# A hybrid transformer layer: the key product in three fp32r terms behind branch A, its tokens split in two parts, and query and value-gate weights loaded by whole megabytes

**Trace summary.** One profiled execution on the slowest core, in us unless ns is written; L12 is line 12 of the kernel. 1 busy time (PEld: TensorE's weight loads), 2 busy tenths in 40 slices (PEclk: granted clock), 3 DMA queues, 4 the chain that ended last, 5 costly groups with the idle time before them and its releaser, 6 DMA issues.

```text
span 265.4 us, 5195 instructions; the slowest of 8 cores (264.4 to 265.4 us)
## 1 busy us (share of the span) xinstructions
PE 258.4 (97%) x2090; PEld 249.2 (94%) x2090; DVE 157.6 (59%) x410; ACT 80.2 (30%) x141; POOL 6.5 (2%) x22
## 2 busy tenths in 40 slices
PE   8998999999999999999999999999999999999995
PEld 8887999999999999999999999999999999999993
DVE  1630699691344551421223368988888898888782
ACT  3364231720612513111111282234033223403400
POOL 0000000000300000000002200000000000000000
PEclk9999999999999999999999999999999999999999
DMA  5999999999998896789999998999999999991002
GB/s 156 301 309 341 328 333 348 242 309 348 343 331 282 280 265 238 278 255 282 330 338 344 322 321 264 317 315 349 324 336 346 338 333 332 323 340 75 0 2 79
DMA packets 18631, 74.97 MB, mean 282 GB/s; under 512 B 1584, under 2 KB 1840, under 8 KB 18608
## 3 DMA queue, kind: packets, MB, share of 16 engines
q1 hardware_dynamic: 18608, 74.64, 86.0%
HBM read 74.11 MB, written 0.52 MB: 281 GB/s over the span
## 4 chain that ended last, share of the span: by engine, by line
PE 86%; DMA 7%; DVE 3%; SPq 3%; issue 1%; ACT 0%
PE psum L831 68%; PE psum L994 12%; DMA ring<-in_w_a 7%; PE psum L888 3%; DVE split_lo L559 1%; SPq L367 1%; SPq L363 1%; DVE scratch L599 1%; PE psum L903 0%; PE psum L843 0%; PE psum L939 0%; PE psum L951 0%; ACT split_hi L492 0%; PE psum L917 0%; SPq L372 0%
## 5 line engine op out<-in xcount | busy, mean ns | idle before, releaser
L831 PEld LDWEIGHTS psum<-scratch,ring 128*128 128x128 f32 x704 | 81.7, 190 | 1.6
L831 PE MATMUL psum<-h,ring 128*128 128x130 f32 (+2 forms) x656 | 80.2, 278 | 1.9 <-DMA ring<-in_w_a 0.9
L831 PE MATMUL psum<-scratch,ring 128*128 128x130 f32 x704 | 82.0, 274 | 0.0
L831 PEld LDWEIGHTS psum<-h,ring 128*128 128x128 f32 x656 | 77.0, 191 | 3.2 <-DMA ring<-in_w_a 1.3
L565 DVE TENSOR_TENSOR split_lo<-ring,split_hi 128x2048 fp32r<-128x2048 f32 x11 | 25.1, 2284 | 0.0
L444 ACT ACTIVATE scratch<-psum,const_sb 128x130 f32<-128x130 f32 (+1 forms) x25 | 9.2, 373 | 51.0 <-PE psum L831 50.9
L748 DVE TENSOR_TENSOR scratch<-psum,scratch 128x130 f32<-128x130 f32 x16 | 4.7, 293 | 30.8 <-PE psum L831 30.3
L542 ACT ACTIVATE parts_hi<-scratch 128x128 fp32r<-128x128 f32 x22 | 6.8, 310 | 51.4 <-DVE scratch L803 51.4
L438 ACT ACTIVATE split_hi<-ring 128x2048 fp32r<-128x2048 f32 x11 | 20.9, 1897 | 0.0
L994 PE MATMUL psum<-split_hi,parts_hi 128*128 128x512 f32 x44 | 19.0, 432 | 0.0
L994 PE MATMUL psum<-split_lo,parts_hi 128*128 128x512 f32 x44 | 17.5, 398 | 0.0
(11 more groups left out here) (134 smaller groups left out, 271.5 us busy)
## 6 DMA issues: line engine op xcount, KB each, us to landing
ring<-in_w_up SPq DMA_DIRECT2D x22, 1024.0 KB, 10.9
ring<-in_w_down SPq DMA_DIRECT2D x11, 1024.0 KB, 11.4
ring<-in_w_a SPq DMA_DIRECT2D x6, 1024.0 KB, 21.7
ring<-in_w_ga SPq DMA_DIRECT2D x8, 768.0 KB, 19.3
ring<-in_w_gc SPq DMA_DIRECT2D x8, 768.0 KB, 6.5
ring<-in_w_gb SPq DMA_DIRECT2D x8, 768.0 KB, 5.6
ring<-in_w_out SPq DMA_DIRECT2D x4, 1024.0 KB, 9.3
ring<-in_w_kq SPq DMA_DIRECT2D x5, 512.0 KB, 8.9
```

The lines of the kernel that those rows point to most:

```text
L831: mm = pe.matmul(bank(z % 4, width), ring[:, n % RING, at + k * P:at + (k + 1) * P], moving[:, k, first:first + width], start=k == 0, stop ...
```

**Timings so far.**

| what | value |
|---|---|
| time, median of 2 runs | 268.15 us (267.87 to 268.43) |
| the profiled execution's own time | 267.35 us |
| its span on the slowest core (all cores) | 265.4 us (264.4 to 265.4) |
| granted TensorE clock, mean of a core | 0.998 to 1.000 |
| busy: TensorE / VectorE / ScalarE | 258.4 / 157.6 / 80.2 us |
| DMA engines, busy share and GB/s, 7 to 11 us | 1.01, 292 |
| the same, 11 to 15.6 us | 0.98, 295 |
| the same, 15.6 to 20 us | 0.99, 319 |
| the same, 20 to 25.5 us | 1.01, 340 |
| the same, 25.5 to 46 us | 0.99, 338 |
| TensorE's waits up to 75 us | 0.9 (first branch-A weights), 0.7 (u), 0.5 in two (q), 0.4 (`split_lo`) us |

**Task.**

```python
def hybrid_layer(x, ...):                       # x: (1, 1024, 1024) fp32
    h = rmsnorm(x, mix_norm_g)
    z = h @ w_in + b_in                         # w_in: 1024 x 6400
    a_b, a_c, a_h, q, k, v, s_u, s_v, gate = jnp.split(z, SPLIT_POINTS, axis=-1)
    y_a = a_b * causal_dwconv(a_c * a_h, conv_a_w)            # branch A, width 512
    y_b = sliding_window_attention(q, k, v, q_norm_g, k_norm_g, attn_sink)
    y_c = spatial_gating(jax.nn.gelu(s_u), jax.nn.gelu(s_v), sgu_norm_g, sgu_w, sgu_b)
    branches = jnp.stack([y_a, y_b, y_c], axis=2)
    proj = jnp.einsum('bsnc,ncd->bsnd', branches, w_branch)
    merged = jnp.sum(jax.nn.sigmoid(gate.reshape(B, S, 3, D)) * proj, axis=2)
    x = x + merged @ w_out
    hf = rmsnorm(x, ffn_norm_g)
    g, val = jnp.split(causal_dwconv(hf @ w_up, conv_f_w), 2, axis=-1)
    return x + (jax.nn.silu(g) * val) @ w_down
```

**Modification.** The key product moves from between branch A's second and third group to behind its last one, and is computed from the split copies in three fp32r terms, 24 matmuls of 256 columns. Its weights become piece 0 of six split pieces. `h` is split in two parts: own tokens as soon as they are there, the others later. Query tiles 2 and 3 and each pair of value-gate input tiles (the `u` tiles) load with one DMA of a megabyte and one semaphore; the two small loads of constants become one, and the older tokens load behind the first branch-A unit. The sum over the older tokens' squares stands behind branch A's third product, not its second. The sum over the key's squares goes into the middle of the value-gate product.

```diff
-STREAM = [("q", 0), ("q", 1), ("u", 0), ("u", 1)] + [("a", i) for i in range(3)] + [("k", 0)]
-STREAM += [("a", i) for i in range(3, 6)]
+STREAM = [("q", 0), ("q", 1), ("u", 0), ("u", 1)] + [("a", i) for i in range(6)] + [("k", 0)]
...
             if stage == "svv":
-                return split_done, min(2 * i + 2, SVV_PIECES)
+                return split_done, min(2 * i + 3, PIECES)
...
         def piece(i):
 
-            at = i % 2 * BLOCK
-            return slice(i * BLOCK, (i + 1) * BLOCK), ring[:, UNIT["svv", i // 2] % RING, at:at + BLOCK]
+            if i == 0:
+                return slice(5 * BLOCK, 6 * BLOCK), ring[:, UNIT["k", 0] % RING, 0:BLOCK]
+            at = (i - 1) % 2 * BLOCK
+            return slice((i - 1) * BLOCK, i * BLOCK), ring[:, UNIT["svv", (i - 1) // 2] % RING, at:at + BLOCK]
...
@@ SyncE
-                if stage == "k":
-                    dst, src = slot[:, 0:BLOCK], w_kq[0]
+                if stage == "q":
+                    dst, src = slot.rearrange("p (b n) -> p b n", b=2), w_kq[3:5].rearrange("b p n -> p b n")
+                elif stage == "k":
+                    sp.dma_start(piece(0)[1], w_kq[0]).then_inc(piece_in[0], 16)
+                    return
...
             sp.dma_start(xo_gains[:, :], x_own).then_inc(x_in, 16)
-            load_q(0, first_in[0])
+            load_q(0, first_in)
             load_q(1, unit_in[0])
-            sp.dma_start(const_sb[:, 0:C_HEADS], const[:, 0:C_HEADS]).then_inc(const_in, 16)
-            load_q(2, first_in[1])
-            load_q(3, unit_in[1])
-            load_u(0, first_in[2])
-            load_u(1, unit_in[2])
-            sp.dma_start(const_sb[:, C_HEADS:C_CONVF], const[:, C_HEADS:C_CONVF]).then_inc(heads_in, 16)
-            load_u(2, first_in[3])
-            load_u(3, unit_in[3])
+            load(1)
+            sp.dma_start(const_sb[:, 0:C_CONVF], const[:, 0:C_CONVF]).then_inc(const_in, 16)
+            for n in range(2, 5):
+                load(n)
             sp.dma_start(xp[:, :, :], x_prev).then_inc(xp_in, 16)
-            for n in range(4, len(STREAM)):
+            for n in range(5, len(STREAM)):
                 load(n)
...
@@ ScalarE
             for j in range(4):
                 bias_q(j)
+            act.wait_ge(h_ready, KD)
+            act.activation(h_hi[:, :, TP:FRAME], h[:, :, TP:FRAME], ACT.Copy).then_inc(h_split, 1)
...
             read_c(1)
-            act.wait_ge(h_ready, KD)
             act.wait_ge(hp_ready, KD)
-            act.activation(h_hi, h[:, :, :], ACT.Copy).then_inc(h_split, 1)
+            act.activation(h_hi[:, :, 0:TP], h[:, :, 0:TP], ACT.Copy).then_inc(h_split, 1)
+            read_c(2)
+            read_c(3)
+
+            def split_piece(i):
+                cols, at = piece(i)
+                act.wait_ge(piece_in[i], 16)
+                act.activation(split_hi[:, cols], at, ACT.Copy).then_inc(split_hi_done, 1)
+
+            for i in range(3):
+                split_piece(i)
             act.wait_ge(z_done, Z_K + 1)
             act.activation(k_sq, bank(Z_K % 4, FRAME), ACT.Square, bias=bias(Z_K, 0)).then_inc(k_squared, 1)
             read(Z_K, k_raw, ACT.Identity, BIAS_OF[Z_K], FRAME)
-            read_c(2)
+            for i in range(3, PIECES):
+                split_piece(i)
             act.wait_ge(k_summed, 1)
-            act.activation(rms_k, bank(4, FRAME), ACT.Sqrt, bias=eps[:, :], scale=1.0 / HD).then_inc(k_rooted, 1)
-            read_c(3)
-            for i in range(SVV_PIECES):
...
+            act.activation(rms_k, bank(3, FRAME), ACT.Sqrt, bias=eps[:, :], scale=1.0 / HD).then_inc(k_rooted, 1)
...
@@ VectorE
+            def split_h(tokens, nth):
+                dve.wait_ge(h_split, nth)
+                dve.tensor_tensor(h_lo[:, :, tokens], h[:, :, tokens], h_hi[:, :, tokens].bitcast(F32),
+                                  ALU.subtract).then_inc(h_split_lo, 1)
+
+            dve.wait_ge(h_ready, KD)
+            split_h(slice(TP, FRAME), 1)
...
             norm_q(3)
-            dve.wait_ge(h_split, 1)
-            dve.wait_ge(h_ready, KD)
             dve.wait_ge(hp_ready, KD)
-            dve.tensor_tensor(h_lo, h[:, :, :], h_hi.bitcast(F32), ALU.subtract).then_inc(h_split, 1)
+            split_h(slice(0, TP), 2)
             branch_a(2)
             split_piece(0)
             split_piece(1)
             branch_a(3)
+            for i in range(2, PIECES):
+                split_piece(i)
             norm_k()
-            for i in range(2, SVV_PIECES):
-                split_piece(i)
...
@@ TensorE
             for j in range(KB):
-                z = conv_z(j)
+                z = Z_A + 3 * j
                 from_h(z, WA)
                 from_h(z + 1, WA)
+                from_h(z + 2)
                 if j == 0:
                     pe.wait_ge(x_rooted, 1)
                     pe.wait_ge(x_added, 2 * (KD - 1))
                     sums(bank(5, TP), ones[:, :], xp_sq[:, 0, :]).then_inc(x_summed, 1)
-                from_h(z + 2)
-                if j == 1:
-                    product(Z_K, h, FRAME, ready=lambda k: (hp_ready, k + 1))
-                if j == 2:
-                    pe.wait_ge(k_squared, 1)
-                    sums(bank(4, FRAME), head_ones, k_sq).then_inc(k_summed, 1)
-
-
-            pe.wait_ge(h_split, 2)
+
+
+            pe.wait_ge(h_split_lo, 2)
+            pe.wait_ge(split_done, 1)
+            pe.wait_ge(*read_of(Z_K - 4))
+            for k in range(KD):
+                cols = slice(5 * BLOCK + k * P, 5 * BLOCK + (k + 1) * P)
+                for part, (a, w) in enumerate(((h_hi, split_hi), (h_hi, split_lo), (h_lo, split_hi))):
+                    mm = pe.matmul(bank(Z_K % 4, FRAME), w[:, cols], a[:, k, :], start=k == 0 and part == 0,
+                                   stop=k == KD - 1 and part == 2)
+            mm.then_inc(z_done, 1)
+
             pe.wait_ge(x_rooted, 2)
             pe.wait_ge(q_rooted, 1)
-            pe.wait_ge(k_rooted, 1)
             for k in range(KD):
-                pe.wait_ge(split_done, ((k + 1) * SVV - 1) // BLOCK + 1)
+                if k == KD // 2:
+                    pe.wait_ge(k_squared, 1)
+                    pe.wait_ge(*read_of(Z_K - 1))
+                    sums(bank(3, FRAME), head_ones, k_sq).then_inc(k_summed, 1)
+                pe.wait_ge(split_done, ((k + 1) * SVV - 1) // BLOCK + 2)
```

More of the change, by code:

```diff
@@ L56 @@
 N_CONST = C_IDENT + P
-Z_Q, Z_U, Z_A, Z_K, Z_A2, Z_GA, Z_GC, Z_GB, Z_OUT, Z_UP = 0, 4, 8, 14, 15, 21, 37, 53, 69, 77
+Z_Q, Z_U, Z_A, Z_K, Z_GA, Z_GC, Z_GB, Z_OUT, Z_UP = 0, 4, 8, 20, 21, 37, 53, 69, 77
 Z_END = Z_UP + 2 * FF_TILES
 BIAS_OF = {Z_K: 0, Z_Q: 1, Z_U: 5, Z_GC: 9, Z_A: 17, Z_GA: 29, Z_GB: 37}
-ACT_READS = list(range(Z_U, Z_A)) + [Z_A, Z_A + 3, Z_K, Z_A2, Z_A2 + 3] + list(range(Z_GA, Z_OUT, 2))
+ACT_READS = list(range(Z_U, Z_A)) + [Z_A + 3 * j for j in range(KB)] + [Z_K] + list(range(Z_GA, Z_OUT, 2))
 DVE_READS = [z for z in range(Z_END) if z not in ACT_READS]
@@ L80 @@
         STREAM += [("down", _r // 2)]
-SVV_PIECES = 5
+PIECES = 6
 UNIT = {name: n for n, name in enumerate(STREAM)}
 def unit_of(z):
-    for z0, stage in ((Z_UP, "up"), (Z_OUT, "out"), (Z_GB, "gb"), (Z_GC, "gc"), (Z_GA, "ga"), (Z_A2 - 6, "a"),
-                      (Z_K, "k"), (Z_A, "a"), (Z_U, "u"), (Z_Q, "q")):
-        if z >= z0 and (z0 != Z_A2 - 6 or z >= Z_A2):
+    for z0, stage in ((Z_UP, "up"), (Z_OUT, "out"), (Z_GB, "gb"), (Z_GC, "gc"), (Z_GA, "ga"), (Z_K, "k"),
+                      (Z_A, "a"), (Z_U, "u"), (Z_Q, "q")):
+        if z >= z0:
             return UNIT[stage, (z - z0) // 2], (z - z0) % 2 * BLOCK
-def conv_z(j):
-    return Z_A + 3 * j if j < 2 else Z_A2 + 3 * (j - 2)
 LAST_Z = {unit_of(z)[0]: z for z in range(Z_END)}
@@ L233, in hybrid_layer @@
         alibi_in = sem("alibi_in")
-        first_in = [sem(f"first_in{n}") for n in range(4)]
+        first_in = sem("first_in")
         xp_in = sem("xp_in")
-        heads_in = sem("heads_in")
         ident_in = sem("ident_in")
@@ L249, in hybrid_layer @@
         h_split = sem("h_split")
+        h_split_lo = sem("h_split_lo")
         split_hi_done = sem("split_hi_done")
         split_done = sem("split_done")
-        svv_in = [sem(f"svv_in{n}") for n in range(SVV_PIECES)]
+        piece_in = [sem(f"piece_in{n}") for n in range(PIECES)]
         z_done = sem("z_done")
@@ L308, in loaded @@
         def loaded(n):
-            return unit_in[n % RING], 16 * sum(STREAM[m][0] != "svv" for m in range(n % RING, n + 1, RING))
+            return unit_in[n % RING], 16 * sum(STREAM[m][0] not in ("k", "svv") for m in range(n % RING, n + 1, RING))
         def freed(n):
             stage, i = STREAM[n]
+            if stage == "k":
+                return split_done, 1
             if stage == "svv":
-                return split_done, min(2 * i + 2, SVV_PIECES)
+                return split_done, min(2 * i + 3, PIECES)
             if stage == "down":
-                return split_done, SVV_PIECES + i + 1
```

(65 more changed lines are left out.)

**Predicted.** TensorE was taken to bound the kernel, busy for 258.4 of 265.4 us. The terms -0.6 + 0.3 + 0.5 + 1.0 - 0.4 gave +0.8 us and a forecast of 268.9 us, range 267.2 to 270.1 us.

**Effect.** About level: a run takes 0.28% less time than it did.

The changed kernel takes 267.21 us (median of 43 runs); the kernel before takes 268.21 us in the same series (42 runs). The ratio is 0.9972, with a 95% interval of 0.9962 to 0.9983: a small gain, 0.17% to 0.38%, where 268.9 us were forecast. The medians are over all runs; the ratio and the mean spans further down leave out the runs in which a die ran at a lower clock (12 of 42 before and 4 of 43 after, and without them the medians are 267.81 and 267.19 us), which is why the ratio lies nearer to 1 than the quotient of the medians. The profiled execution of the changed kernel took 266.81 us, with spans of 264.0 to 265.0 us by core.

A forecast was written before the change was run, and what follows sets the result against it.

The forecast's parts named there:

- everything behind 66.5 us: From the first gate product to the end: claimed to keep its length, so no term in the sum.
- The front: All work up to 66.5 us, where the change was taken to act: five terms summing to +0.8 us.
- The loads, a later start of branch A by 0.3 us: Start: query tiles 2 and 3 arriving together, branch A starting near 26.0 us, not 25.65 us; net cost 0.3 us.
- The sum over the older tokens' squares one product later: Middle: VectorE's first branch-A read moves from 33.58 to about 35.5 us; the sixth branch-A product waits, +0.5 us.
- The wait for the key's weight split: Behind branch A: VectorE reaches the key's weight piece at 48.4 us, splits it in 1.2 us; TensorE waits about 1.0 us.
- The key product in three terms: Work removed: 24 matmuls of 256 columns take 2.9 us against 3.5 us for the key before, saving 0.6 us.
- The lost wait in the value-gate product: In the value-gate product: its wait of 0.4 us for a later weight piece goes, -0.4 us.

**Why the prediction was wrong.**

The forecast was 268.9 us, no change that counts, from a sum of +0.8 us. Measured were 267.21 us, against 268.21 us before in the same series: a ratio of 0.9972 (0.9962 to 0.9983). The mean span of the eight cores fell from 265.09 to 264.56 us.

**The main cause is a position that the prediction passed over.** It said that everything behind 66.5 us, where the first gate product starts, keeps its length. The change also moves the exponential of the attention scores on ScalarE from behind the sixth gate read to behind the seventh. Before, ScalarE held the seventh gate in its PSUM bank until 91.25 us, behind a table load of 1.28 us, a wait for VectorE, an exponential of 1.27 us and a second table load of 1.28 us. TensorE's product four places on, the first of the second gate stage, needs that bank: it was idle for 0.27 us and started at 91.72 us. Now the gate is read at 87.96 us and the product starts at 91.28 us. The stretch from the first gate product to the end went from 199.10 us to 198.56 us in the mean of the cores. Two runs show it from both sides: with the exponential alone put back in the changed kernel the stretch was 199.03 us, the mean span 265.05 us and the time 267.65 us; with the late positions alone (the exponential, the scaling, the turning and the copy of the probabilities one gate later each) in the kernel before, it was 198.51 us, the mean span 264.56 us and the time 267.25 us (ratio 0.9976, 0.9958 to 0.9993), the gain of the whole change within the runs' uncertainty.

The Trainium skill, page "ScalarE: Activation LUTs", section "What ACT_TABLE_LOAD costs", gives about 1283 ns for a table load and another 1380 ns of drain for each switch of table set. The traces agree with the first figure (1.28 us). The second doesn't show as time of its own where nothing else is waited for: the changed kernel's exponential starts at 89.64 us, right behind a load that began at 88.35 us.

**The front was forecast at +0.8 us and is worth about nothing.** With only the exponential put back, the changed kernel's mean span was 265.05 us over 11 runs, against 265.09 us before over 23 (standard error of the difference about 0.06 us). In the one profiled execution of each kernel the front came to +0.17 us in the mean of the cores: branch A started 0.41 us later, and the way from there to the first gate product was 0.24 us shorter. Term by term, by start times in these executions:

- *The loads, a later start of branch A by 0.3 us: right, at +0.41 us.* Query tiles 2 and 3 come together and TensorE waits 1.13 us for them on the slowest core, and there not for the spatial-gate weights, for which half a microsecond was foreseen. The wait for the first branch-A weights is gone. With the loads alone in the kernel before, branch A started 0.46 us later. The four kernels that have these loads start branch A at 25.1 to 25.6 us in the mean, the two that have the old ones at 24.9 and 25.0 us.
- *The sum over the older tokens' squares one product later, forecast as +0.5 us because VectorE then reads branch A's bank late: this step failed, -0.08 us.* The loss is there: TensorE is idle for 0.32 us ahead of the sixth branch-A product, which starts 0.49 us later than two products of 1.80 us behind the sum would need (35.51 - 31.43 - 3.59 us). The gain was left out. Before, TensorE came to this sum before VectorE had added up the squares: two products and the sum took 4.38 us in the mean of the cores, against 3.81 us after (three products and the sum, less one product), which is 0.57 us. Five of eight cores before wait there for VectorE, by 0.17 to 0.78 us; after the change none does. The prediction read one core, whose trace marks no wait at the sum, and yet 4.30 us pass there too (29.95 - 25.65). With the loads alone, which bring these tokens later, the wait was 1.25 us on every core and the time 269.24 us (ratio 1.0049). With the same loads and the sum one product later, in the changed kernel, it is gone, and the 0.32 us are what is left; the later sum was not run alone.
- *The wait for the key's weight split, +1.0 us: right, at +0.98 us.* The trace has 0.81 us idle, and the key product starts 0.98 us later than in the same kernel with an unsplit key product (13.61 us against 12.63 us behind the last wait of branch A).
- *The key product in three terms, -0.6 us: too much for the product itself, -0.38 us.* It takes 2.89 us, and 3.27 us in fp32, where the prediction had read 3.5 us from a row whose length includes the end of its last matmul. Another 0.3 us comes in the value-gate product behind it (14.52 us against 14.81 us), which the prediction did not have. Together that is -0.7 us, for a wait of about +1.0 us: the form costs 0.3 us here. With the key product in fp32 at the same place, the way from branch A to the first gate product was 40.41 us in the mean of the cores, not 40.73 us, and the mean span 264.25 us (8 runs), not 264.56 us (39 runs).
- *The lost wait in the value-gate product, -0.4 us: too little, -0.74 us.* Its wait of 0.4 us goes, and with it 0.54 us of start time (57.62 us, where the matmuls' step of 0.15 us would have given 57.08 us). The product took 14.83 us before and takes 14.52 us with 0.43 us of key sums now inside it. That makes 14.83 - 14.52 + 0.43 = 0.74 us saved; the rest is part of the 0.3 us of the point above.

These add up to +0.41 - 0.08 + 0.98 - 0.38 - 0.74 = +0.19 us, close to the +0.17 us of the traces. The failed steps are thus one whole term put at nothing (the stretch behind 66.5 us, -0.54 us) and, in the front, the sum over the older tokens counted as a loss only (0.58 us too much) and the value-gate term (0.3 us too little saved); the key product's term, 0.2 us too large a saving, hid a part of that. One effect of the front is plain: the way from branch A to the first gate product varied from 40.52 to 41.52 us over the cores before, with the arrival of the older tokens, and is now 40.70 to 40.75 us on all.

The Trainium skill, page "DMA: Bandwidth & Descriptors", section "Bandwidth", has the rule to batch DMAs to a megabyte or more for 75% of the peak rate, from transfers issued by GpSimd; here SyncE issues them. By it the larger loads would have brought branch A forward. The traces show no higher rate: from 7 to 25.5 us the slowest core moved 313 GB/s before and 315 GB/s after (weighted means of the four windows, of which these are after):

```profile
7.00:11.00 4.00, 3.11 (x28) 2.92 (x27) 2.29 (x10) 0.54 (x2) 0.00 (x0) 1.00 1.01 305
11.00:15.60 4.60, 3.47 (x31) 3.28 (x30) 3.14 (x12) 2.06 (x5) 0.00 (x0) 1.00 0.97 302
15.60:20.00 4.40, 4.37 (x39) 4.17 (x38) 1.10 (x3) 3.52 (x8) 0.00 (x0) 1.00 1.03 350
20.00:25.50 5.50, 5.43 (x46) 5.18 (x46) 0.79 (x2) 2.12 (x5) 0.00 (x0) 1.00 0.99 305
```

Each line gives the window, its length, the busy time of TensorE, of its weight loads, of VectorE, ScalarE and GpSimd, and then the granted clock, DMA share and GB/s. The DMA engines were already busy all the time (share 0.98 to 1.01 before) with several loads queued: the first branch-A weights landed 17.53 us after their issue at 8.08 us. One semaphore for a megabyte then only tells TensorE later that the first half is there, in keeping with the wait for query tiles, which went from 0.17 to 1.13 us.

**What to carry to other kernels.**

Read a diff to its end and give each moved line a term of its own, even a changed index far behind the part that the title names: here one position on ScalarE, which is busy for 30% of the span, outweighed the whole front. For every long block on a helper engine ask which PSUM bank read stands behind it and which product, four places on, wants that bank. Look at all cores before a wait is called absent, and let products that need no late data run ahead of a wait for it.

**What the runs showed that was not expected.**

- A wait costs TensorE more than its idle time. The 0.27 us idle in the second gate stage cost 0.44 us of start time, the 0.32 us idle in branch A 0.49 us, the 0.81 us idle ahead of the key product 0.98 us. Each time it is 0.17 us more than the idle time; where this goes was not traced.
- The value-gate product in three terms took 14.81 us behind an fp32 key product and 14.52 us behind one in three terms, both with the fp32 key sums in the middle. About 0.2 us of it is at the entry: 0.34 us between its first two matmuls (51.16 and 51.50 us), not 0.15 us. The rest was not traced further.
